# Down projections of a gated MLP: 16 of 22 inner tiles as seven Strassen block products

**Trace summary.** One profiled execution on the slowest core, in us unless ns is written; L12 is line 12 of the kernel. 1 busy time (PEld: TensorE's weight loads), 2 busy tenths in 40 slices (PEclk: granted clock), 3 DMA queues, 4 the chain that ended last, 5 costly groups with the idle time before them and its releaser, 6 DMA issues. The chain is left out here.

```text
span 2166.8 us, 26682 instructions
## 1 busy us (share of the span) xinstructions
PE 2146.3 (99%) x10219; PEld 1771.1 (82%) x10219; DVE 1330.1 (61%) x1425; ACT 832.1 (38%) x1312; POOL 1075.4 (50%) x664
## 2 busy tenths in 40 slices
PE   9999999999999999999999999999999999999999
PEld 8777778778888888888888898887788888888887
DVE  7766777667777777444544244286777777774442
ACT  6555452444443443111344433434443444441110
POOL 2222117687777773222543333266878777742220
PEclk9999999999999999999999999999999999999999
DMA  6211103022222224322321021031222222242221
GB/s 205 59 50 31 44 11 142 24 88 87 79 80 79 85 88 155 98 88 73 110 86 59 20 79 59 20 136 30 78 86 80 79 88 88 69 156 97 97 68 78
DMA packets 50429, 174.80 MB, mean 81 GB/s; under 512 B 6080, under 2 KB 8192, under 8 KB 50304
## 3 DMA queue, kind: packets, MB, share of 16 engines
q1 hardware_dynamic: 42816, 147.49, 20.8%
q10 hardware_dynamic: 7488, 25.61, 3.2%
HBM read 139.23 MB, written 29.66 MB: 78 GB/s over the span
## 5 line engine op out<-in xcount | busy, mean ns | idle before, releaser
L2039 POOL TENSOR_TENSOR w_hi<-w_raw,ones 128x1024 fp32r<-128x1024 f32 x54 | 105.8, 1959 | 494.3 <-PE pj L328 170.3
L1637 POOL TENSOR_TENSOR w_lo<-w_sum,w_hi 128x512 fp32r<-128x512 f32 x176 | 274.2, 1570 | 103.0 <-ACT w_hi L1631 103.0
L1896 POOL TENSOR_TENSOR w_lo<-w_raw,w_hi 128x1024 fp32r<-128x1024 f32 x44 | 105.9, 2407 | 342.1 <-ACT w_hi L1891 342.1
L1631 ACT ACTIVATE w_hi<-w_sum 128x512 fp32r<-128x512 f32 x176 | 106.4, 628 | 318.7 <-POOL w_sum L1652 169.4
L1706 PE MATMUL pj<-t_hi,w_hi 128*128 128x512 f32 x520 | 203.1, 391 | 7.6 <-DVE ffn_v L1781 7.6
L1637 POOL TENSOR_TENSOR w_lo<-w_raw,w_hi 128x512 fp32r<-128x512 f32 x132 | 172.7, 1309 | 64.1 <-ACT w_hi L1631 64.1
L1706 PE MATMUL pj<-t_hi,w_lo 128*128 128x512 f32 x520 | 202.8, 390 | 0.0
L1706 PE MATMUL pj<-t_lo,w_hi 128*128 128x512 f32 x520 | 202.7, 390 | 0.0
L1891 ACT ACTIVATE w_hi<-w_raw 128x1024 fp32r<-128x1024 f32 x44 | 46.6, 1059 | 317.6 <-PE dn L1748 168.7
L1706 PE MATMUL pj<-xb_hi,w_hi 128*128 128x512 f32 x348 | 136.3, 392 | 2.6 <-issue 2.6
L1706 PE MATMUL pj<-xa_hi,w_hi 128*128 128x512 f32 x348 | 136.2, 391 | 2.6 <-POOL w_lo L1637 2.6
(11 more groups left out here) (390 smaller groups left out, 5520.1 us busy)
## 6 DMA issues: line engine op xcount, KB each, us to landing
w_raw<-weights SPq DMA_DIRECT2D x187, 512.0 KB, 3.5
gated_rows<-ffn_gated SPq DMA_DIRECT2D x40, 512.0 KB, 2.6
act_stage<-gated_rows ACTq DMA_DIRECT2D x32, 512.0 KB, 4.3
x_first<-x_t SPq DMA_DIRECT2D x8, 512.0 KB, 7.5
res<-x_t SPq DMA_DIRECT2D x8, 512.0 KB, 6.5
act_stage<-gated_rows SPq DMA_DIRECT2D x8, 512.0 KB, 5.6
scratch<-res ACTq DMA_DIRECT2D x8, 512.0 KB, 2.6
res<-scratch SPq DMA_DIRECT2D x8, 512.0 KB, 7.4
```

Source lines behind the costliest of these rows:

```text
L1631: act.activation(f.cut(t, whi), f.source(j, name), ACT.Copy).then_inc(c_high, 1)
L1637: pool.tensor_tensor(f.cut(t, wlo), f.source(j, name), f.cut(t, whi).bitcast(F32), ALU.subtract).then_inc(c_ready, 1)
L1896: pool.tensor_tensor(wlo[:, n % W_RING, :], raw[:, n % RAW_RING, :], whi[:, n % W_RING, :].bitcast(F32), ALU.subtract).then_inc(w_ready, 1)
L2039: pool.tensor_tensor(whi[:, w, :], raw[:, r, :], ones[:, 0:1].to_broadcast([P, D]), ALU.mult).then_inc(w_high, 1)
```

**Old kernel.**

| what | value |
|---|---|
| time, median of 3 runs | 2170.07 us (2169.73 to 2171.21) |
| profiled execution | 2168.6 us, span 2166.8 us |
| PE busy | 2146.3 us (99%), 10219 matmuls |
| DVE busy | 1330.1 us (61%) |
| POOL busy | 1075.4 us (50%) |
| ACT busy | 832.1 us (38%) |

**Reference program.**

```python
def conv_ffn(x, norm_g, w_up, conv_w, conv_b, w_down):
    h = causal_depthwise_conv(rms_norm(x, norm_g) @ w_up, conv_w, conv_b)
    g, u = jnp.split(h, 2, axis=-1)
    return (jax.nn.silu(g) * u) @ w_down
...
        x = x + conv_ffn(x, ffn_norm_g[layer], ffn_w_up[layer], ffn_conv_w[layer],
                         ffn_conv_b[layer], ffn_w_down[layer])
```

**Patch.** Inner tiles 4 to 19 make eight pairs. Their down products are done in eight blocks per layer; a block (two pairs deep, four output tiles wide) takes seven products of 12 matmuls, 672 per layer in place of 768. The other six tiles stay plain, as a chunk of 4 and one of 2. The activation sums T of a pair are made in place by VectorE in the up stage, after the gated rows have gone out to DRAM, and follow them there; the next rows are gated into the same tiles once the sums are out. In the down stage a pair comes back as seven half tiles, is split by ScalarE and VectorE, and VectorE adds products straight onto `res`. Weight sums and splits are made as in the up stage. In ScalarE's order the copy of the first product of a round moves ahead of a cut.

```diff
-DOWN_ORDER = (FC - 2, 0, 1, 2, FC - 1, *range(3, FC - 2))
-DOWN_SIZES = (4, 4, 4, 4, 2, 4)
+DOWN_ORDER = (FC - 2, 0, 1, 2, 3, FC - 1)
+DOWN_SIZES = (4, 2)
+PAIR0 = 4
+N_PAIR = 8
+N_BLOCK = N_PAIR
...
+        def pe_block(pe, f, m, name):
+            l, j, c = f.l, FC + m, m // 2
+            t = prod(j, name) - 1
+            pe.wait_ge(c_ready, l * N_PROD * N_UP + t + 1)
...
+            elif name == "a22":
+                pe.wait_ge(parts, l * LAYER_PARTS + block_part(m, "e22"))
+            elif name == "s4":
+                pe.wait_ge(parts, l * LAYER_PARTS + block_part(m, "c22"))
...
+            for d in range(2):
+                for q in range(2):
...
+                    for i, (w, x) in enumerate(((whi, 0), (whi, 1), (wlo, 0))):
+                        ins = pe.matmul(room[:, d * HALF:(d + 1) * HALF], f.cut(t, w)[:, at0:at0 + P], f.pair_block(2 * c + q, x, name),
...
         def dve_gated(dve, f, j):
...
-                dve.wait_ge(a_out, f.l * 16 * (FC - 2) + 16 * (j - 1))
+                before = out_at(j - 2) if j < PAIR0 + 2 else out_at(j - 2 - j % 2 + 1) + 1
+                dve.wait_ge(a_out, 16 * (f.l * A_OUT + before))
...
+        def dve_pair_t(dve, f, r):
+            b11, b12, b21, b22 = (f.ab[:, i, h * HALF:(h + 1) * HALF] for i in range(2) for h in range(2))
...
+            dve.tensor_tensor(b22, b22, b12, ALU.subtract).then_inc(tt_made, 1)
...
+            dve.tensor_tensor(b12, b12, b11, ALU.subtract).then_inc(tt_made, 1)
...
+            dve.tensor_tensor(b11, b11, b22, ALU.add).then_inc(tt_made, 1)
...
+            dve.tensor_tensor(b21, b21, b11, ALU.subtract).then_inc(tt_made, 1)
...
+        def dve_pair_split(dve, f, q):
...
+            for i, (a, b) in enumerate(((0, 3 * HALF), (3 * HALF, 7 * HALF))):
+                ins = dve.tensor_tensor(lo[i], src[:, a:b], hi[i].bitcast(F32), ALU.subtract)
...
+        def dve_block(dve, f, m):
...
+            dve_block_add(dve, f, m, "u2", u, f.block_room("s2"))
+            if m >= N_BLOCK - 2:
+                dve_block_done(dve, f, m, "u2")
+                for row, half in ((1, 1), (1, 0), (0, 1)):
+                    to = f.res_of(m, row, half)
+                    dve.tensor_tensor(to, u, to, ALU.add).then_inc(parts, 1)
+                dve_block_done(dve, f, m, "v12")
+            dve_block_prod(dve, f, m, "s3")
+            dve_block_add(dve, f, m, "e22", f.res_of(m, 1, 1), f.block_room("s3"))
+            if m + 2 < N_PAIR:
+                dve_pair_split(dve, f, m + 2)
...
+            dve_block_add(dve, f, m, "c22", f.res_of(m, 1, 1), f.block_room("s1"))
+            dve_block_prod(dve, f, m, "a22")
+            dve_block_add(dve, f, m, "e21", f.res_of(m, 1, 0), f.block_room("a22"))
...
                 dve_taps(dve, f, j, 0)
+                if j >= PAIR0 + 2 and j % 2 == 0:
+                    dve_pair_t(dve, f, (j - PAIR0 - 2) // 2)
                 dve_c12(dve, f, j)
...
+        def sp_pair_out(sp, f, r):
+            sp.wait_ge(tt_made, f.l * SUMS + 3 * (KC // 2) + 4 * r + 4)
+            sp.dma_start(gated_rows[PAIR0 // 2 + r, :, 2 * S:4 * S], f.ab[:, :, :].rearrange("p a s -> p (a s)")).then_inc(a_out, 16)
...
                 if j >= 3:
                     sp_gated_out(sp, f, j - 3)
-                sp_up_load(sp, f, f.T0 + 2 * j + 1)
+                    if j - 3 > PAIR0 and j % 2 == 0:
+                        sp_pair_out(sp, f, (j - 3 - PAIR0) // 2)
+                sp_load(sp, f.T0 + 2 * j + 1)
```

More of the change, by code:

```diff
@@ L29 @@
 N_PROD = 7
[L30 to L31 removed]
+DOWN_ORDER = (FC - 2, 0, 1, 2, 3, FC - 1)
+DOWN_SIZES = (4, 2)
 LAST = len(DOWN_SIZES) - 1
+PAIR0 = 4
+N_PAIR = 8
+N_BLOCK = N_PAIR
+N_UP = FC + N_BLOCK
+AC = len(DOWN_ORDER) + N_PAIR
+A_OUT = FC - 2 + N_PAIR
+SUMS = 3 * (KC // 2) + 4 * N_PAIR
 ML_DV = 256
@@ L267, in td @@
         def td(n):
-            return n - sum(min(max(n - t, 0), 2 * FC) for t in (T_FFN0, T_FFN1))
+            up = sum(min(max(n - t, 0), 2 * FC) for t in (T_FFN0, T_FFN1))
+            return n - up - sum(min(max(n - t - 2 * FC - DOWN_SIZES[0], 0), 2 * N_BLOCK) for t in (T_FFN0, T_FFN1))
         def pe_take(pe, j):
@@ L1505, in program @@
         SH = 8
-        SLOTS = 8
-        STAGED = [p for p in range(FC) if DOWN_ORDER[p] < FC - 2]
+        STAGED = [p for p in range(len(DOWN_ORDER)) if DOWN_ORDER[p] < FC - 2]
         FIRST_PRODS = ("a11", "s1", "a12", "s4", "s2", "s3", "a22")
@@ L1525, in program, with block_parts, block_part, act_at @@
         ALL_PARTS = len(FIRST_PARTS) + len(PARTS) * (FC - 1)
+        def block_parts(m):
+            shared = ("v22", "v21", "v12") if m >= N_BLOCK - 2 else ()
+            return ("u1",) * (m >= 2) + ("u2",) + shared + ("e22", "c22", "e21", "a11", "c12")
+        def block_part(m, name):
+            return ALL_PARTS + sum(len(block_parts(i)) for i in range(m)) + block_parts(m).index(name) + 1
+        LAYER_PARTS = block_part(N_BLOCK - 1, "c12")
+        def act_at(p):
+            return p if p < DOWN_SIZES[0] else p + N_PAIR
+        def pair_at(q):
+            return DOWN_SIZES[0] + q
+        def out_at(j):
+            return j + 1 + max(0, (j - PAIR0) // 2)
         def chunk_at(c):
@@ L1612, in gated_source, with pair_block, block_room, res_of @@
                 if p in STAGED:
-                    return self.stage[:, 2 * (STAGED.index(p) % STAGES), :]
-                return self.a[DOWN_ORDER[p] % 2][:, :]
+                    return self.stage[:, (0, 2, 4, 0)[STAGED.index(p)], :]
+                return self.a[DOWN_ORDER[p] % 2]
+            def pair_block(self, q, part, name):
+                i = ("a11", "a12", "s4", "s2", "s1", "a22", "s3").index(name)
+                b, t = self.pair[(q + 2) % 4][part]
+                return b[:, i * HALF:(i + 1) * HALF] if i < 3 else t[:, (i - 3) * HALF:(i - 2) * HALF]
+            def block_room(self, name):
+                return self.room({"a11": 0, "a12": 0, "s2": 1, "s3": 2, "a22": 2, "s1": 3, "s4": 3}[name])
+            def res_of(self, m, row, half):
+                d = KC // 2 * (m % 2) + row
+                return res[:, d:d + 3:2, half * HALF:(half + 1) * HALF]
         def raw_landed(eng, n):
@@ L1622, in act_cut @@
             name = (PRODS if j else FIRST_PRODS)[i]
+            first = N_PROD * FC
             if t < 2 * W_RING:
                 act.wait_ge(tile_done, td(f.T0 - W_RING + t // 2 + 1))
+            elif first <= t < first + 2 * W_RING:
+                act.wait_ge(tile_done, td(f.T1 + DOWN_SIZES[0] - W_RING + (t - first) // 2 + 1))
             else:
-                act.wait_ge(prod_done, f.l * N_PROD * FC + t - 2 * W_RING + 1)
+                act.wait_ge(prod_done, f.l * N_PROD * N_UP + t - 2 * W_RING + 1)
             if name[0] == "a":
@@ L1669, in pe_room @@
             if name == "a12":
-                pe.wait_ge(p1_copied, l * FC + j + 1)
+                pe.wait_ge(p1_copied, l * (FC + 2) + j + 1)
             elif j and name == "s4":
-                pe.wait_ge(parts, l * ALL_PARTS + part(j, "c22"))
+                pe.wait_ge(parts, l * LAYER_PARTS + part(j, "c22"))
             elif j == 0:
@@ L1737, in pe_down @@
                     pe.wait_ge(gated, f.l * FC + FC)
+                elif c == LAST and d < 4:
+                    pe.wait_ge(parts, f.l * LAYER_PARTS + block_part(N_BLOCK - 1, ("a11", "u2", "e21", "c12")[d]))
                 else:
@@ L1791, in dve_c21 @@
         def dve_c21(dve, f, j):
-            dve.wait_ge(prod_done, f.l * N_PROD * FC + prod(j, "a22"))
+            dve.wait_ge(prod_done, f.l * N_PROD * N_UP + prod(j, "a22"))
             if j:
@@ new lines, in dve_pair_split, with dve_block_add @@
+        def dve_pair_split(dve, f, q):
+            dve.wait_ge(act_hi, f.l * AC + pair_at(q) + 1)
+            hi, lo = f.pair[(q + 2) % 4]
+            src = f.pair_stage[q == 1]
+            for i, (a, b) in enumerate(((0, 3 * HALF), (3 * HALF, 7 * HALF))):
+                ins = dve.tensor_tensor(lo[i], src[:, a:b], hi[i].bitcast(F32), ALU.subtract)
+            ins.then_inc(act_lo, 1)
+        def dve_block_add(dve, f, m, name, to, room):
+            dve.tensor_tensor(to, room.rearrange("p (a s) -> p a s", a=2), to, ALU.add).then_inc(parts, 1)
@@ new lines, in dve_block_done, with dve_block_prod @@
+        def dve_block_done(dve, f, m, name):
+            dve.wait_ge(parts, f.l * LAYER_PARTS + block_part(m, name))
+        def dve_block_prod(dve, f, m, name):
+            dve.wait_ge(prod_done, f.l * N_PROD * N_UP + prod(FC + m, name))
+        def dve_block(dve, f, m):
+            u = f.u[m % 2][:, :, :]
+            if m >= 2:
+                dve_block_prod(dve, f, m, "a11")
+                dve_block_done(dve, f, m - 2, "u2")
+                dve_block_add(dve, f, m, "u1", u, f.block_room("a11"))
+            dve_block_prod(dve, f, m, "s2")
+            if m >= 2:
+                dve_block_done(dve, f, m, "u1")
+                dve_block_done(dve, f, m - 2, "c12")
+            else:
```

(138 more changed lines are left out.)

191 lines of the change are left out of this document (109 added, 82 removed).

**After the run.** Run time went up by 4.2%.

The changed kernel takes 2261.27 us against 2169.9 us, a ratio of 1.0422 (95% interval 1.041 to 1.0435): slower by 91.4 us. The profiled execution took 2260.72 us, with a span of 2258.9 us.

A forecast was written before the change was run, and what follows sets the result against it. The prediction took TensorE to set the time in both stages, with VectorE nearly as tight. From 2170 us, less 44 for removed matmuls, plus 72 up-stage stalls and 44 down-stage waits, came 2242; it predicted 2240 us, 2190 to 2275.

The forecast's parts named there:

- The up stage as the place of the loss: Up stage: T sums on VectorE delay the second U sum that a22 needs; TensorE has about half a microsecond of room.
- The size of the term, 4.5 us per pair or 72 us: Up stage: four T sums take 6 us, perhaps 5, stalling TensorE 4.5 us per pair, times 16 pairs: 72 us.
- The matmuls removed, 43.6 us: Down stage: 672 matmuls per layer for 768 save TensorE 21.8 us per layer, 43.6 us in all.
- waits for VectorE would give back 40 to 56 us: Down stage: TensorE's waits for VectorE's splits and added sums cost 20 to 28 us per layer; 44 us entered the total.
- The low parts of a pair: Down stage, first six blocks: VectorE's split of 3584 columns takes 8.7 us, losing some 3 us in each block.
- The wait behind the three extra sums: Down stage, last two blocks: three added sums on SBUF stand ahead of VectorE's other additions, and a22 waits some 4 us.
- The rival in the prediction: Both stages: fast SBUF operations make T sums 38 us, down stage loses almost nothing; near 2162 us; chance of faster 0.13.

**Why the prediction was right, and where its terms were off.**

The main cause: the activation sums T of each pair stand on VectorE in the up stage, in a round that had hardly any room, and stop TensorE 16 times. With the four sums gone, the stores no longer waiting for them and the rest of the new work in place, the kernel took 2164.4 us, for 2261.27 us with them and 2169.9 us before the change. So the sums, with the wait that they put ahead of the stores, cost 96.9 us, more than the whole loss of 91.4 us.

- **The up stage as the place of the loss: right.** TensorE's product a22 waits for a running sum of VectorE, the second U sum of a round. The prediction read that VectorE had only 0.44 us to wait behind it, so that each microsecond of T sums beyond about half a microsecond would stop TensorE. Measured: in the first layer rounds with sums take 25.06 us for 19.07 us, and the U sum is what ends TensorE's wait. With the same sums moved to where VectorE had been waiting, the kernel took 2196.67 us. The work was the same, so 64.6 us of the loss came from where it stood. The room was smaller than read: the U sum came 3.53 us later and TensorE idled 3.28 us, so TensorE had 0.25 us.

- **The size of the term, 4.5 us per pair or 72 us: too small, and composed otherwise.** The two up stages lost 95.7 us, about 6.0 us per pair. The idle time was smaller than forecast, 3.28 us: the sums took 4.04 us and not 5 or 6, two of them in 0.69 us each while GpSimd stood still (from 685.8 to 689.7 us of the trace), and the operation behind them was 0.84 us shorter for the same reason. GpSimd waited for ScalarE, which itself waited 3.69 us for VectorE: VectorE's own lateness made the sums cheaper. The step that the prediction left out was the clock. Behind each such stall the next matmuls started 0.43 us apart, the 1.2 GHz level, in most rounds for about 6 us, which adds 2.7 us. Over both layers it is 45.2 us of longer matmuls beside 50.5 us of idle time. The Trainium skill ("TensorE: Matmul & The Clock Gate", "Part 1: The HAM clock gate") describes two clock levels, with idling leading to the lower one; the rows agree on both levels (0.43 and 0.227 us from start to start), though the same stall did not lead there every time (last section).

- **The matmuls removed, 43.6 us: right as work, and largely lost again as forecast.** The down stages became 10.0 us shorter. The forecast was that waits for VectorE would give back 40 to 56 us, set at 44; 33.6 us were given back. The low parts of a pair were priced at 8.7 us and took 5.4 us (3.1 + 2.3), so TensorE waited 3.2 us in the first block, as forecast, but about 1 us and not 3 in the middle ones. The wait behind the three extra sums was 4.0 us in the seventh block, as forecast, but 0.8 us in the last. Cutting the low parts of the later pairs and these extra sums to a few columns took 22.4 us off the time, which shows that VectorE's work was the larger part of what was given back.

- **Not foreseen: the passage into the second layer, 6.6 us.** The last chunk of the down stage has two tiles and not four, so its outputs come twice as fast, and VectorE is still adding and normalising them while TensorE idles 4.2 us and then runs at the lower clock. It is still there in the kernel with the sums gone. The cause is read from the timelines; no run tests it.

- **The rival in the prediction, near 2162 us (2164 by its own terms) with all sums at their fast time, did not occur.** Two of four sums ran at the fast time, and two more slowly. That kernel could not be had by making them smaller either: cut to 8 columns they still took 2.0 us per pair, and the time was 2229.11 us, 64.7 us above the kernel without sums where the rival reckoned 38 us for them.

- **A second way of the same sums to cost** was not in the prediction: the store of a pair waits for them in SyncE's queue, and the weight loads stand behind it. In the changed kernel this lies under the stall: with the load ahead of the store the kernel took 2253.3 us, 8.0 us less, but TensorE idled as long in the up stages (31.65 us each for 31.6 us), and the gain was matmuls at the full clock. In the kernel with sums of 8 columns ScalarE waited 3.35 us for late weights, and a second stall of some 2.0 us followed in the next round.

So the total, 2240 us forecast and 2261.27 us measured, came out near in part by luck. The up stages were short by 23.7 us, because a stall taken too long made up for only part of a fall of the clock that was left out; the passage added 6.6 us, and the down stages were 10.4 us better than forecast. With the sums and their wait gone, the whole change gains 5.2 us (2164.4 us against 2169.64 us measured beside it), of the 43.6 us that the removed matmuls are.

**What to carry to other kernels.**

Fewer matmuls pay only where the engine that joins their results has room for the extra sums; read from its timeline how long it waits in each round before the product that TensorE's next accumulation depends on, and hold the new work against that, not against its busy share. Put new operations where that engine already waits, and price a stall of TensorE by its idle time and by the half-speed matmuls that may follow. A store that waits for a result makes the loads behind it in the same queue late (ScalarE waited 3.35 us here), which shows once no longer stall hides it.

**What the hardware showed that was not expected.**

- An operation of VectorE on two SBUF inputs with 8 columns took 1.22 us when it began 0.1 us after a GpSimd operation of 1.30 us; it ended with it. Free of GpSimd, the same form took 0.17 us. Its cost was that of the wait and hardly that of its size. The Trainium skill ("SBUF — State Buffer", "SBUF: two separate sides") calls the port pair that the two share an exclusive lock for a whole instruction; the trace agrees.

- The clock fell behind all 16 gaps of 3.28 us in the changed kernel's up stages, but with the weight load ahead of the store it fell behind 14 of 16 gaps of the same length (granted 1.00 behind the first of a layer, 0.50 behind the third). It fell behind some gaps of 2.23 us and not behind others (0.72 and 1.00 granted in two rounds of one run), behind 2 of 16 gaps of 1.8 us, and not behind gaps of 1.26 us. What decides it stays open.
